# Odd layer of a two-layer decoder step: head normalisation and output projection as one block, fed by weights loaded ahead

## The chip, the cores and the metric

The kernel runs on one core of one Trainium2 chip, as one program. The metric is the device time of one execution in microseconds (us). The engines are TensorE (PE in the rows, with its weight loads as PEld), VectorE (DVE), ScalarE (ACT), GpSimd (POOL) and SyncE, whose queue (SPq) issues most of the DMA transfers. TensorE's granted clock is written as a share of full speed: 1.00 is 2.4 GHz and 0.50 is 1.2 GHz.

## The reference

The program is one inference step of two layers over 256 prompt tokens and 64 sample tokens (8 sequences of 8), 320 tokens in all, with a model width of 1024. All arithmetic is float32. The change lies in the mixer of the second (odd) layer:

```
y, s_new = rwkv7_scan(rh, wh, kh, vh, kk, ah, s_rwkv)         # mixer C, 8 heads x 64 = 512 columns
mu  = mean(y, axis=-1);  var = mean(square(y - mu), axis=-1)    # per head
y   = ((y - mu) * rsqrt(var + GN_EPS)).reshape(B, T, 512) * lnx_w + lnx_b
y   = y + (sum(rh * kh * r_k, axis=-1) * vh).reshape(B, T, 512) # the kernel's BON
y_c = y * g                                                     # the kernel's G
y_d = (retention output, normalised) * silu(gate_d)             # mixer D, 512 columns
out = dot(concatenate([y_c, y_d]), w_out)                       # w_out is 1024 x 1024
x   = x + g1 * out
```

After it come an adaptive RMS norm and the eight-expert feed-forward network with two experts for each token. The states of both mixers are outputs too (`rwkv_prompt`, `rwkv_sample`).

## The kernel before, in words

Activations lie transposed: columns of the model on the 128 partitions, the 320 tokens (TOK) along the free axis, so the width of 1024 is KT = 8 tiles of 128x320 and the 512 columns of mixer C are 4 such tiles, with two heads of 64 in each. PSUM is `PS`, 8 banks of 512 float32.

The program is a sequence of phases. Each is a block in which every engine has its own instruction list, with semaphores between them; at its end all engines meet at a barrier, and nothing of the next phase starts before it. In the odd layer the order is: `retention_phase` (mixer D, which leaves its result in tiles 4 to 7 of `Y`), `odd_keys_phase` (projections of mixer C; it loads `BO`, a block matrix of ones that sums over a head, and `PICK`, which copies a head's row back to its 64 partitions), `rwkv_chunks_phase` (the recurrence), `rwkv_output_and_residual` (the code that is changed), and `moe_phase` (the experts).

`rwkv_chunks_phase`. SyncE first issues two masks and eight loads of 128 KB for the sample states. When VectorE has written `UU`, SyncE stores it to DRAM (`scratch_u`, line 1719) and reads it back in another layout (line 1721). Only then can VectorE run the triangular solve, a strictly ordered chain of small instructions (lines 1985 and 1987). Its result makes a second trip through DRAM (lines 1723 and 1725), and TensorE waits for that at the first of eight recurrence steps. A step is 16 small matmuls for each of five products, with VectorE and ScalarE between them. TensorE's other work of the phase, before the steps, doesn't need the solve. At the end the states `SO` are stored: the sample states after step 6, the prompt state last (lines 1727 and 1729), and SyncE waits for both before the barrier.

`rwkv_output_and_residual` is two blocks. In `rwkv_output_phase` SyncE loads `BO` once more (as `BO2`) and then all of `w_out_odd`, 4 MB in five transfers (`Panels.early`). TensorE sums each head of `YT` (line 2043), VectorE centres and squares all four tiles at once as 128x1280, TensorE sums the squares (line 2047), and VectorE and ScalarE form the reciprocal root on 128x1280 and apply it, `lnx_w`, `lnx_b`, `BON` and `G`. The sums come out on all 128 partitions, each head's sum repeated 64 times. Then `project_phase` runs eight output tiles one after another. Each is 8 matmul calls (k = 0 to 7; the profile counts each float32 call as two instructions, line 413), and the first call of the first tile reads tile 0 of `Y`. VectorE adds each output tile to the residual `X` (`gated_residual`, lines 463 to 467), ScalarE squares it (line 201), and TensorE adds the squares into bank 7 for the next norm (`RootMean.add`, line 206) between the tiles, two tiles late.

Of the kernel before, what the change touches and what calls it, by code (L numbers as in the profile page):

```python
# [6 lines left out]
F32 = mybir.dt.float32  # L7
# [5 lines left out]
P = 128  # L13
# [70 lines left out]
def hybrid_step(nc, io, stop=None):  # L84
# [4 lines left out]
    def sb(name, shape, dt=F32):  # L89
        return stage[-1].enter_context(nc.sbuf_tensor(name, shape, dt))  # L90
# [9 lines left out]
    def uniq(name):  # L100
        names[0] += 1
        return f"{name}_{names[0]}"
# [876 lines left out]

    def rwkv_output_and_residual(YT, G, BON, Y):  # L980

        ring, tmp = Panels(io["w_out_odd"], 0, D, 2), sb(uniq("residual_tmp"), [P, NS])
        rwkv_output_phase(YT, G, BON, Y, ring.early)
        project_phase(io["w_out_odd"], 0, D, 2, Y, gated_residual(1, 0, tmp), False, ring, mean=RootMean(7, H))

    def swiglu_engines(R, RING, HT, T1, panel_in, up_done, down_done, silu_done, hid_done, acc_done):
# [431 lines left out]

    def odd_keys_phase(AR, BK, VS, G, BON, PEND, Y):

# [7 lines left out]
        WUP, GUP = sb("WUP", [P, W_MIX]), sb("GUP", [P, 2, W_MIX])  # L1428
        BO, PICK, RESET = sb("BO", [P, P]), sb("PICK", [P, 4, P]), sb("RESET", [P, TOK])
        LD, AA, KK, T4, T5 = (sb(n, [P, 4, TOK]) for n in ("LD", "AA", "KK", "T4", "T5"))  # L1430
# [248 lines left out]

    def rwkv_chunks_phase(AR, BK, VS, PEND, YT):  # L1680

# [7 lines left out]
        GM, ROWS = sb("GM", [64, 2, 64]), sb("sample_rows", [64, NB])  # L1689
        SO, ST = sb("SO", [P, 1 + NB, 4, HD]), sb("ST_c", [P, 1 + NB, 4, HD])  # L1690
        SN = SO[:, 1:]
        GE, BKN, VV = sb("GE", [64, NCH, NH, 64]), sb("BKN", [64, NCH, 512]), sb("VV", [64, NCH, 512])
# [18 lines left out]
        with nc.Block() as block:  # L1711
            @block.sync
            def _(sp):
                sp.dma_start(GM[:], io["chunk_mask"]).then_inc(masks_in, 16)
                sp.dma_start(ROWS[:], io["sample_rows"]).then_inc(masks_in, 16)
                for b in range(NB):
                    sp.dma_start(SN[:, b], io["state_rwkv"][b].rearrange("(i g) v k -> (g v) i k", g=2)).then_inc(states_in, 16)
                sp.wait_ge(m_out, 6)
                sp.dma_start(scratch_u.rearrange("q s t -> s q t"), UU[:]).then_inc(moved, 16)
                sp.wait_ge(moved, 16)  # L1720
                sp.dma_start(UB, scratch_u).then_inc(moved, 16)
                sp.wait_ge(solved, 1)
                sp.dma_start(scratch_w, WB_).then_inc(moved, 16)
                sp.wait_ge(moved, 48)
                sp.dma_start(UU[:], scratch_w.rearrange("q s t -> s q t")).then_inc(moved, 16)
                sp.wait_ge(so_out, 4)
                sp.dma_start(io["rwkv_sample"].rearrange("b (i g) v k -> (g v) b i k", g=2), SO[:, 1:]).then_inc(stored, 16)
                sp.wait_ge(so_out, 5)
                sp.dma_start(io["rwkv_prompt"].rearrange("o (i g) v k -> (g v) (o i) k", g=2), SO[:, 0]).then_inc(stored, 16)
                sp.wait_ge(stored, 32)  # L1730

# [190 lines left out]
            def _(act):  # L1922
# [14 lines left out]
                for s in range(STEPS):  # L1937
# [16 lines left out]
                    if s == 5 or s == 6:  # L1954
                        for n in range(2 * (s - 5), 2 * (s - 5) + 2):
                            act.wait_ge(so_turned, n + 1)
                            act.activation(SO[:, 1 + 2 * n:3 + 2 * n], PS[:, 6 + n % 2, :].rearrange("p (b i k) -> p b i k", b=2, i=4), ACT.Copy).then_inc(so_out, 1)
                act.wait_ge(so_turned, 5)
                act.activation(SO[:, 0], PS[:, 6, 0:256].rearrange("p (i k) -> p i k", i=4), ACT.Copy).then_inc(so_out, 1)

# [65 lines left out]

    def rwkv_output_phase(YT, G, BON, Y, early):

        BO, SQ = sb("BO2", [P, P]), sb("SQ_c", [P, 4, TOK])
        loaded, mean_mm, centred, var_mm, rs, rooted, chain_sem = (sem("g_" + n) for n in (  # L2030
            "loaded", "mean_mm", "centred", "var_mm", "rs", "rooted", "chain"))

        with nc.Block() as block:
            @block.sync
            def _(sp):
                sp.dma_start(BO[:], io["head_ones"]).then_inc(loaded, 16)
                early(sp)

            @block.tensor
            def _(pe):  # L2040
                pe.wait_ge(loaded, 16)
                for i in range(4):
                    mm = pe.matmul(PS[:, i, 0:TOK], BO[:], YT[:, i, :], start=True, stop=True)
                mm.then_inc(mean_mm, 1)
                pe.wait_ge(centred, 1)
                for i in range(4):
                    mm = pe.matmul(PS[:, 4 + i, 0:TOK], BO[:], SQ[:, i, :], start=True, stop=True)
                mm.then_inc(var_mm, 1)

            @block.scalar  # L2050
            def _(act):
                act.wait_ge(rs, 1)
                act.activation(SQ[:], SQ[:], ACT.Sqrt).then_inc(rooted, 1)

            @block.vector
            def _(dve):
                chain = Chain(dve, chain_sem)
                dve.wait_ge(mean_mm, 1)
                chain.link(dve.scalar_tensor_tensor(YT[:], PS[:, 0:4, 0:TOK], -1.0 / HD, YT[:], ALU.mult, ALU.add))
                dve.tensor_tensor(SQ[:], YT[:], YT[:], ALU.mult).then_inc(centred, 1)  # L2060
                dve.wait_ge(var_mm, 1)
                dve.tensor_scalar(SQ[:], PS[:, 4:8, 0:TOK], 1.0 / HD, GN_EPS, ALU.mult, ALU.add).then_inc(rs, 1)
                dve.wait_ge(rooted, 1)
                chain.link(dve.reciprocal(SQ[:], SQ[:]))
                chain.link(dve.tensor_tensor(YT[:], YT[:], SQ[:], ALU.mult))
                for i in range(4):
                    w, b = (VT[:, VOFF[name] + i:VOFF[name] + i + 1] for name in ("lnx_w", "lnx_b"))
                    last = dve.tensor_scalar(YT[:, i, :], YT[:, i, :], w, b, ALU.mult, ALU.add)
                chain.link(last)
                chain.link(dve.tensor_tensor(YT[:], YT[:], BON[:], ALU.add))  # L2070
                chain.link(dve.tensor_tensor(Y[:, 0:4, :], YT[:], G[:], ALU.mult))

# [838 lines left out]
    def run():  # L2911
# [20 lines left out]
        with ExitStack() as odd:  # L2932
# [10 lines left out]
            G, BON = sb("G_c", [P, 4, TOK]), sb("BON", [P, 4, TOK])  # L2943
            if done() or done() or phase(odd_keys_phase, AR, BK, VS, G, BON, PEND, Y):
                return
            YT = sb("YT", [P, 4, TOK])
            if phase(rwkv_chunks_phase, AR, BK, VS, PEND, YT) or phase(rwkv_output_and_residual, YT, G, BON, Y):
                return
# [133 lines left out]
```

## Time and profile before

| | us |
|---|---|
| median of 3 runs | 2298.69 (2294.56 to 2300.51) |
| profiled execution | 2293.76 |
| its span, first to last instruction | 2292.2 |
| TensorE busy | 1980.9 |
| VectorE busy | 587.9 |
| ScalarE busy | 402.2 |
| mean granted TensorE clock | 0.922 |

The busy times are sums over a span in which the work changes many times, so they say little about one stage. The stage that is changed lies between 1361.9 and 1438.3 us of the span; stretches of it are read one by one in the rows below.

### The profile page before, as it was taken

What the parts mean: (1) busy time and instruction counts of PE and PEld (TensorE: products, weight loads), DVE (VectorE), ACT (ScalarE), POOL (GpSimd) and SP (SyncE); (2) the same over time, 40 slices, a digit from 0 to 9 for tenths busy, and PEclk for the clock granted to TensorE, in tenths of its full rate; (3) what the DMA queues carried; (4) which work ended last, traced back from release to release, by engine and by line L of the source; (5) the groups of instructions that cost most, each with busy time, mean ns of one, the idle gap of its engine ahead of it and who ended that gap; (6) DMA issues with size and microseconds to landing.
All of it is one profiled execution on the core that took longest, in us unless ns stands there. A gap on an engine that the chain in (4) does not pass through costs nothing. (4 is left out here: it accounts for less than half of the span.)

```text
span 2292.2 us, 54953 instructions
## 1 busy us (share of the span) xinstructions
PE 1980.9 (86%) x24267; PEld 1370.0 (60%) x24267; DVE 587.9 (26%) x1474; ACT 402.2 (18%) x1101; POOL 71.6 (3%) x130
## 2 busy tenths in 40 slices
PE   6979577777689999989897786899999999999975
PEld 4755355555557777656566774666776676666633
DVE  2023244444520000123155533311112111111103
ACT  2004233333310000011132310211111111011102
POOL 0000010110000000000000000000010000000001
PEclk9998788998989999989998668999999999999987
DMA  8329699999582323085521030998999898879894
GB/s 266 128 75 387 191 342 279 340 329 277 207 293 74 110 74 128 0 282 183 155 74 33 13 90 7 344 394 328 372 383 373 334 367 329 326 275 382 332 408 168
DMA packets 265433, 541.59 MB, mean 236 GB/s; under 512 B 27509, under 2 KB 74674, under 8 KB 265196
## 3 DMA queue, kind: packets, MB, share of 16 engines
q1 hardware_dynamic: 250374, 490.26, 60.5%
q0 software_dynamic: 13088, 45.49, 5.8%
q8 instruction: 193, 3.16, 0.5%
q10 hardware_dynamic: 1734, 2.32, 0.4%
q14 instruction: 44, 0.36, 0.0%
HBM read 523.28 MB, written 14.75 MB: 235 GB/s over the span
## 5 line engine op out<-in xcount | busy, mean ns | idle before, releaser
L2461 PE MATMUL PS<-moe_ring,moe_X 128*32 128x256 f32 (+1 forms) x5760 | 310.2, 366 | 24.4 <-DMA moe_ring<-in_moe_w 18.1
L2461 PEld LDWEIGHTS PS<-moe_ring,moe_X 128*32 128x32 f32 x5760 | 192.2, 111 | 126.6 <-issue 19.1
L2481 PE MATMUL PS<-moe_ring,moe_HT 128*32 128x256 f32 x4224 | 258.0, 380 | 2.0 <-DVE moe_Y L2734 1.7
L1034 PE MATMUL PS<-H,ffn_ring 128*128 128x320 f32 x704 | 191.7, 436 | 3.5 <-ACT H L238 3.5
L2461 PE MATMUL PS<-moe_ring,H 128*32 128x256 f32 (+1 forms) x3456 | 184.8, 365 | 4.6 <-issue 4.6
L2481 PEld LDWEIGHTS PS<-moe_ring,moe_HT 128*32 128x32 f32 x4224 | 142.8, 111 | 66.0 <-issue 5.7
L1034 PEld LDWEIGHTS PS<-H,ffn_ring 128*128 128x128 f32 x704 | 135.0, 192 | 60.0 <-issue 4.9
L2616 ACT ACTIVATE moe_silu<-PS 128x128 f32<-128x128 f32 (+1 forms) x144 | 38.7, 269 | 659.0 <-PE PS L2461 659.0
L2461 PEld LDWEIGHTS PS<-moe_ring,H 128*32 128x32 f32 x3456 | 116.2, 111 | 63.7 <-issue 7.6
L413 PE MATMUL PS<-H,w_ring 128*128 128x320 f32 x512 | 144.9, 446 | 10.8 <-DMA w_ring<-in_w_in_even 5.6
L741 PE MATMUL PS<-ident,KV 128*128 128x128 f32 x832 | 119.5, 301 | 36.6 <-DMA KV<-in_cache_win_kv 22.7
L2716 DVE TENSOR_TENSOR moe_hid<-moe_silu,PS 128x128 f32<-128x128 f32 x120 | 34.5, 288 | 428.8 <-ACT moe_silu L2616 428.7
L741 PEld LDWEIGHTS PS<-ident,KV 128*128 128x128 f32 x832 | 101.4, 154 | 63.8 <-DMA KV<-in_cache_win_kv 27.0
L413 PEld LDWEIGHTS PS<-H,w_ring 128*128 128x128 f32 x512 | 99.8, 196 | 53.2 <-DMA w_ring<-in_w_in_even 5.7
L1045 PE MATMUL PS<-ffn_hidden,ffn_ring 128*128 128x320 f32 x352 | 94.9, 432 | 0.0
L823 DVE COPY KTT<-PS 128x512 f32<-128x512 f32 x104 | 71.4, 690 | 71.0 <-PE PS L741 70.7
L828 ACT ACTIVATE KTT<-PS 128x512 f32<-128x512 f32 x104 | 61.8, 597 | 156.8 <-PE PS L741 156.8
L2734 DVE TENSOR_TENSOR moe_Y<-moe_Y,PS 128x256 f32<-128x256 f32 x120 | 50.5, 421 | 151.0 <-PE PS L2481 151.0
L1204 PE MATMUL PS<-H,d_ring 128*128 128x320 f32 x256 | 79.1, 458 | 5.3 <-DMA d_ring<-in_w_in_odd 5.3
L1045 PEld LDWEIGHTS PS<-ffn_hidden,ffn_ring 128*128 128x128 f32 x352 | 66.9, 190 | 27.8
L1485 PE MATMUL PS<-H,c_ring 128*128 128x320 f32 (+1 forms) x240 | 69.4, 447 | 8.0 <-DMA c_ring<-in_w_in_odd 8.0
L1204 PEld LDWEIGHTS PS<-H,d_ring 128*128 128x128 f32 x256 | 49.4, 200 | 34.9 <-issue 12.4
(486 smaller groups left out, 2005.7 us busy)
## 6 DMA issues: line engine op xcount, KB each, us to landing
moe_ring<-in_moe_w SPq DMA_DIRECT2D x168, 1024.0 KB, 9.9
moe_ring<-in_moe_w SPq DMA_DIRECT2D x40, 2048.0 KB, 15.9
ada_ring<-in_ada_w SPq DMA_DIRECT2D x24, 2048.0 KB, 14.5
KV<-in_cache_win_kv SPq DMA_DIRECT2D x80, 512.0 KB, 16.2
KV<-in_cache_moba_kv SPq DMA_DIRECT2D x64, 512.0 KB, 14.4
KV<-in_cache_moba_kv POOLq DMA_DIRECT2D x64, 512.0 KB, 10.2
ffn_ring<-in_ffn_w SPq DMA_DIRECT2D x14, 2048.0 KB, 12.0
moe_ring<-in_moe_w SPq DMA_DIRECT2D x32, 512.0 KB, 7.6
```

Of the source, the lines that this page charges most:

```text
L413: last = pe.matmul(PS[0:width, banks[g % B], 0:TOK], RING[:, n % R, k, m:m + width], rhs[:, k, :], start=(k == 0), stop=(k == KT - 1))
L741: tr = pe.transpose(PS[:, KBANK[t % 3], i * P:(i + 1) * P], KV[:, j % SLOTS, s, x, 0, i * P:(i + 1) * P], ident[:])
L823: copy(KTT[:, j % 2, s, odd], PS[:, KBANK[t % 3], :].rearrange("p (i k) -> p i k", k=P)).then_inc(done, 1)
L828: return act.activation(out, in_, ACT.Copy)
L1034: mm = pe.matmul(PS[:, 2 * (f % 2) + w, 0:TOK], RING[:, (n + w) % R, k, m * P:(m + 1) * P], rhs[:, k, :], start=(k == 0), stop=(k == KT - 1))
L1045: mm = pe.matmul(PS[:, 4 + o, 0:TOK], RING[:, n % R, k, o * P:(o + 1) * P], HT[:, k0 + k, :], start=(k0 + k == 0), stop=(k0 + k == FT - 1))
L1204: mm = pe.matmul(PS[:, TILE[g % 2], 0:TOK], RING[:, n % R, k, m * P:(m + 1) * P], H[:, k, :], start=(k == 0), stop=(k == KT - 1))
L1485: mm = pe.matmul(PS[0:rows, g % 2, 0:TOK], RING[:, n % R, k, m * P:m * P + rows], H[:, k, :], start=(k == 0), stop=(k == KT - 1))
L2461: mm = pe.matmul(PS[32 * j:32 * j + 32, i % 2, 0:2 * w].rearrange("p (a n) -> p a n", a=2), X[:, k, UNIT * u:UNIT * (u + 1)], RING[:, slot ...
L2481: mm = pe.matmul(PS[32 * g:32 * g + 32, 3, 0:256], HT[:, i % 2, 32 * j:32 * j + 32], rows[:, 256 * g:256 * (g + 1)], start=(j == 0), stop= ...
L2616: act.activation(SIL[:, i % 2, 0:w], PS[:, i % 2, 0:w], ACT.Silu).then_inc(silu_done, 1)
L2734: last = dve.tensor_tensor(Y[:, buf, u, :], Y[:, buf, u, :], part, ALU.add)
```

## The change

`rwkv_output_phase` and the projection that followed it become one block, `OddOutput.run`.

- Weights. `w_out_odd` is held as two halves of 2 MB: `LOW` (the rows that meet the retention result, tiles 4 to 7 of `Y`) and `HIGH` (the rows that meet mixer C, tiles 0 to 3). `LOW` is loaded in `rwkv_chunks_phase`, issued by SyncE right after the sample states and ahead of the store of `UU`. `HIGH` is loaded at the start of the new block. `BO` and `PICK` stay in memory from `odd_keys_phase`, and the second load of `BO` is gone.
- Statistics. The four head sums of a kind go to four 32-row strips of one bank, so VectorE and ScalarE form means and reciprocal roots on one 128x320 tile; `PICK` matmuls spread them to 128 partitions, one call for each of the four tiles, and the wide steps are done tile by tile. ScalarE does the squaring. `lnx_b` is added to `BON` instead of to `YT`.
- Projection. TensorE opens output tiles 0 to 5 with their four retention calls each, in between the statistics. As each of the four mixer C tiles is ready it gives one call to each of the six open tiles. Tiles 6 and 7 follow whole. All `RootMean.add` calls come after the last tile.
- Store. The prompt state goes to a tile of its own, `SOP`, and its store is waited for at the end of the new block (`state_stored`).

The diff, cut to its core:

```diff
 rwkv_chunks_phase, SyncE
                     sp.dma_start(SN[:, b], io["state_rwkv"][b].rearrange("(i g) v k -> (g v) i k", g=2)).then_inc(states_in, 16)
+                ahead.load_retention_half(sp)
                 sp.wait_ge(m_out, 6)
                 sp.dma_start(scratch_u.rearrange("q s t -> s q t"), UU[:]).then_inc(moved, 16)
...
-                sp.dma_start(io["rwkv_prompt"]..., SO[:, 0]).then_inc(stored, 16)
-                sp.wait_ge(stored, 32)
+                sp.dma_start(io["rwkv_prompt"]..., SOP[:]).then_inc(ahead.state_stored, 16)
+                sp.wait_ge(stored, 16)
...
+        def load_retention_half(self, sp):
+            sp.dma_start(self.LOW[:], io["w_out_odd"][W_MIX:D].rearrange("(k p) n -> p k n", p=P)).then_inc(self.low_in, 16)
...
 OddOutput.run, TensorE (rwkv_output_phase and project_phase are gone)
+                    for i in range(4):
+                        mm = head_sums(i, 6, YT)
+                    mm.then_inc(summed, 1)
+                    pe.wait_ge(low_in, 16)
+                    retention_half(0)
+                    pe.wait_ge(means_set, 1)
+                    for i in range(2):
+                        spread(i, MEANS).then_inc(means_spread, 1)
+                    retention_half(1)
+                    pe.wait_ge(centred, 1)
+                    spread(2, MEANS).then_inc(means_spread, 1)
+                    pe.wait_ge(centred, 2)
+                    spread(3, MEANS).then_inc(means_spread, 1)
+                    retention_half(2)
+                    pe.wait_ge(centred, 3)
+                    for i in range(4):
+                        pe.wait_ge(squared, i + 1)
+                        mm = head_sums(i, 7, SQ)
+                    mm.then_inc(var_mm, 1)
+                    for g in range(3, OPEN):
+                        retention_half(g)
+                    pe.wait_ge(centred, 4)
+                    pe.wait_ge(inverted, 1)
+                    pe.wait_ge(high_in, 16)
+                    for i in range(2):
+                        spread(i, ROOTS).then_inc(roots_spread, 1)
+                    for i in range(4):
+                        if i < 2:
+                            pe.wait_ge(scaled, i + 1)
+                            spread(i + 2, ROOTS).then_inc(roots_spread, 1)
+                        pe.wait_ge(y_set, i + 1)
+                        for g in range(OPEN):
+                            rwkv_part(g, i)
+                    for g in range(OPEN, KT):
...
+                        retention_half(g)
+                        for i in range(4):
+                            rwkv_part(g, i)
+                    for k in range(KT):
+                        mean.add(pe, k)
...
 VectorE
+                    dve.tensor_scalar(MEANS[:], PS[:, 6, 0:TOK], -1.0 / HD, None, ALU.mult).then_inc(means_set, 1)
+                    for i in range(4):
+                        dve.wait_ge(means_spread, i + 1)
+                        dve.tensor_tensor(YT[:, i, :], YT[:, i, :], PS[:, SPREAD_BANK[i], 0:TOK], ALU.add).then_inc(centred, 1)
...
+                    dve.reciprocal(ROOTS[:], ROOTS[:]).then_inc(inverted, 1)
...
+                        dve.scalar_tensor_tensor(YT[:, i, :], PS[:, SPREAD_BANK[i], 0:TOK], w[:, i:i + 1], YT[:, i, :], ALU.mult, ALU.mult).then_inc(scaled, 1)
```

`head_sums` and `spread` are one matmul call each with 320 columns, `retention_half` is four calls, `rwkv_part` one.

## Rows read from the trace of the kernel before

**Rows 1.** Stretches: length, busy time (instructions) by engine, PEclk, DMA share, GB/s.

```profile
1293.00:1346.70 53.70, 53.69 (x825) 51.15 (x827) 15.52 (x37) 11.84 (x23) 0.00 (x0) 0.50 0.01 2
1346.70:1357.00 10.30, 8.95 (x236) 8.04 (x233) 3.04 (x9) 3.52 (x7) 0.00 (x0) 1.00 0.34 78
...
1363.70:1392.00 28.30, 8.07 (x16) 4.82 (x16) 18.59 (x11) 1.27 (x1) 0.00 (x0) 0.62 0.48 147
1392.50:1398.00 5.50, 5.44 (x11) 3.55 (x12) 0.00 (x0) 0.00 (x0) 0.00 (x0) 0.51 0.00 0
1398.00:1432.30 34.30, 34.30 (x163) 22.71 (x165) 5.88 (x21) 3.29 (x7) 0.00 (x0) 1.00 0.00 1
...
1438.30:2292.20 853.90, 786.66 (x14939) 527.27 (x14939) 145.95 (x440) 109.49 (x377) 34.71 (x53) 0.97 0.91 343
```

**Rows 2.** Two recurrence steps, same view and columns as rows 1.

```profile
1329.00:1338.20 9.20, 9.20 (x148) 8.64 (x146) 4.38 (x10) 0.86 (x2) 0.00 (x0) 0.50 0.01 2
...
1347.10:1352.50 5.40, 5.14 (x147) 4.78 (x146) 1.78 (x5) 2.06 (x4) 0.00 (x0) 1.00 0.01 3
```

**Rows 3.** Timeline of the changed stage: start, length, engine, line, [idle before <-releaser].

```profile
1353.24 0.39 SPq L1727 DMA_DIRECT2D out_rwkv_sample<-SO  x1
...
1358.97 0.39 SPq L1729 DMA_DIRECT2D out_rwkv_prompt<-SO  x1
1361.94 0.35 SPq L2036 DMA_DIRECT2D BO<-in_head_ones  x1
1361.96 1.28 ACT L2053 ACT_TABLE_LOAD   x1 [3.02 <-PEq L2907]
...
1363.69 4.14 PE L2043 MATMUL PS<-YT,BO 128*128 128x320 f32 x8 [5.18 <-DMA BO<-in_head_ones]
...
1377.74 8.15 DVE L2064 RECIPROCAL SQ_c<-SQ_c 128x1280 f32<-128x1280 f32 x1 [1.34 <-ACT SQ_c L2053]
...
1418.14 4.57 PE L413 MATMUL PS<-Y,w_ring 128*128 128x320 f32 x16
...
1432.21 0.48 PE L206 MATMUL PS<-H,ones 128*32 128x80 f32 x16
...
1433.29 0.47 ACT L201 ACTIVATE H<-X 128x320 f32<-128x320 f32 x1 [4.31 <-DVE X L467]
```

**Rows 4.** Timeline of the recurrence phase around the two trips through DRAM.

```profile
1238.19 0.50 SPq L1719 DMA_DIRECT2D scratch_u<-UU  x1
...
1245.73 0.15 DVE L1985 TENSOR_TENSOR solve_scratch<-solve_scratch 80x1 f32<-80x1 f32 x1 [2.65 <-DMA solve_scratch<-scratch_u]
...
1293.01 5.32 PE L1804 MATMUL PS<-VV,UU 32*32 32x64 f32 x48 [12.70 <-DMA UU<-scratch_w]
```

**Rows 5.** DMA, 1236.5 to 1246.5: GB/s in 40 equal slices; issues, KB, us to landing.

```profile
GB/s 34 12 9 14 32 186 252 151 228 241 225 246 205 179 162 137 135 133 132 124 169 44 0 0 0 0 0 164 213 115 426 279 115 0 66 0 0 0 0 0
...
scratch_u<-UU SPq DMA_DIRECT2D x1, 320.0 KB, 4.2
solve_scratch<-scratch_u SPq DMA_DIRECT2D x1, 320.0 KB, 3.2
```

**Rows 6.** DMA, 1360 to 1395, columns as in rows 5.

```profile
GB/s 132 0 0 77 202 303 333 283 274 289 309 296 325 379 386 386 389 386 222 28 0 0 0 0 0 0 0 0 0 0 0 0 0 0 0 0 0 0 0 0
...
w_ring<-in_w_out_odd SPq DMA_DIRECT2D x1, 2048.0 KB, 11.4
```

**Rows 7.** DMA issues, 1352 to 1361.5: the two stores of the states.

```profile
out_rwkv_sample<-SO SPq DMA_DIRECT2D x1, 1024.0 KB, 6.5
out_rwkv_prompt<-SO SPq DMA_DIRECT2D x1, 128.0 KB, 1.9
```

**Rows 8.** Groups by form, 1100 to 1230: count, busy us, mean ns, idle before.

```profile
L1398 DVE RECIPROCAL d_tmp<-d_tmp 128x320 f32<-128x320 f32 x1 | 2.2, 2152 | 4.7 <-ACT d_tmp L1334 4.7
...
L1403 DVE TENSOR_TENSOR Y<-Y,PS 128x320 f32<-128x320 f32 x4 | 1.9, 487 | 2.8 <-PE PS L1287 2.6
...
L1527 PE MATMUL PS<-T,BO 128*32 128x320 f32 x8 | 0.7, 445 | 0.0
```

More of the change, by code:

```diff
@@ L978, in even_output_and_dense @@
         dense.run()
[L980 to L984, printed above, removed]
     def swiglu_engines(R, RING, HT, T1, panel_in, up_done, down_done, silu_done, hid_done, acc_done):
@@ L1417, in _, with odd_keys_phase @@
                 ada.scales(dve, chain, 3)
-    def odd_keys_phase(AR, BK, VS, G, BON, PEND, Y):
+    def odd_keys_phase(AR, BK, VS, G, BON, PEND, Y, BO, PICK):
         R, ORDER = 2, (12, 13, 14, 4, 5, 6, 7, 0, 1, 2, 3, 8, 9, 10, 11)
@@ L1428, in odd_keys_phase @@
         WUP, GUP = sb("WUP", [P, W_MIX]), sb("GUP", [P, 2, W_MIX])
-        BO, PICK, RESET = sb("BO", [P, P]), sb("PICK", [P, 4, P]), sb("RESET", [P, TOK])
+        RESET = sb("RESET", [P, TOK])
         LD, AA, KK, T4, T5 = (sb(n, [P, 4, TOK]) for n in ("LD", "AA", "KK", "T4", "T5"))
@@ L1678, in _, with rwkv_chunks_phase @@
                 dve.tensor_tensor(BON[:], PS[:, 4:8, 0:TOK], v, ALU.mult)
-    def rwkv_chunks_phase(AR, BK, VS, PEND, YT):
+    def rwkv_chunks_phase(AR, BK, VS, PEND, YT, SOP, ahead):
         NQ, NPC, PACKS, STEPS = NCH * NH, SEQ // CH, NS // CH, SEQ // CH
@@ L1689, in rwkv_chunks_phase @@
         GM, ROWS = sb("GM", [64, 2, 64]), sb("sample_rows", [64, NB])
-        SO, ST = sb("SO", [P, 1 + NB, 4, HD]), sb("ST_c", [P, 1 + NB, 4, HD])
-        SN = SO[:, 1:]
+        SO, ST = sb("SO", [P, NB, 4, HD]), sb("ST_c", [P, 1 + NB, 4, HD])
+        SN = SO
         GE, BKN, VV = sb("GE", [64, NCH, NH, 64]), sb("BKN", [64, NCH, 512]), sb("VV", [64, NCH, 512])
@@ L1726, in _ @@
                 sp.wait_ge(so_out, 4)
-                sp.dma_start(io["rwkv_sample"].rearrange("b (i g) v k -> (g v) b i k", g=2), SO[:, 1:]).then_inc(stored, 16)
+                sp.dma_start(io["rwkv_sample"].rearrange("b (i g) v k -> (g v) b i k", g=2), SO[:]).then_inc(stored, 16)
                 sp.wait_ge(so_out, 5)
-                sp.dma_start(io["rwkv_prompt"].rearrange("o (i g) v k -> (g v) (o i) k", g=2), SO[:, 0]).then_inc(stored, 16)
-                sp.wait_ge(stored, 32)
+                sp.dma_start(io["rwkv_prompt"].rearrange("o (i g) v k -> (g v) (o i) k", g=2), SOP[:]).then_inc(ahead.state_stored, 16)
+                sp.wait_ge(stored, 16)
             @block.gpsimd
@@ L1956, in _ @@
                             act.wait_ge(so_turned, n + 1)
-                            act.activation(SO[:, 1 + 2 * n:3 + 2 * n], PS[:, 6 + n % 2, :].rearrange("p (b i k) -> p b i k", b=2, i=4), ACT.Copy).then_inc(so_out, 1)
+                            act.activation(SO[:, 2 * n:2 * n + 2], PS[:, 6 + n % 2, :].rearrange("p (b i k) -> p b i k", b=2, i=4), ACT.Copy).then_inc(so_out, 1)
                 act.wait_ge(so_turned, 5)
-                act.activation(SO[:, 0], PS[:, 6, 0:256].rearrange("p (i k) -> p i k", i=4), ACT.Copy).then_inc(so_out, 1)
+                act.activation(SOP[:], PS[:, 6, 0:256].rearrange("p (i k) -> p i k", i=4), ACT.Copy).then_inc(so_out, 1)
             @block.vector
@@ L2025, in _ @@
                         sample_states(2 * (s - 3))
[L2027 to L2071, printed above, removed]
@@ L2943, in run @@
             G, BON = sb("G_c", [P, 4, TOK]), sb("BON", [P, 4, TOK])
-            if done() or done() or phase(odd_keys_phase, AR, BK, VS, G, BON, PEND, Y):
+            BO, PICK = sb("BO", [P, P]), sb("PICK", [P, 4, P])
+            if done() or done() or phase(odd_keys_phase, AR, BK, VS, G, BON, PEND, Y, BO, PICK):
                 return
-            YT = sb("YT", [P, 4, TOK])
-            if phase(rwkv_chunks_phase, AR, BK, VS, PEND, YT) or phase(rwkv_output_and_residual, YT, G, BON, Y):
+            YT, SOP = sb("YT", [P, 4, TOK]), sb("SOP", [P, 4, HD])
+            output = OddOutput(odd)
+            if phase(rwkv_chunks_phase, AR, BK, VS, PEND, YT, SOP, output) or phase(output.run, YT, G, BON, Y, BO, PICK):
                 return
```

74 lines of the change are left out of this document (added).

## The prediction

> **What bounds the kernel now.** First the stretches [rows 1]. The experts run from 1438.3 us to the end, with TensorE busy 786.7 of 853.9 us, and load nothing before the barrier in front of them. So the change can shift that part, not shorten it, and what counts is how early the barrier comes. The changed stage shows what is to be had. From 1363.7 to 1392.0 TensorE works 8.1 of 28.3 us and VectorE 18.6: the statistics bind. From 1392.5 to 1432.3 TensorE is busy without a gap: the projection binds. The two don't overlap, although half of the projection (the retention tiles) needs nothing of the statistics.
>
> Then the timeline of the stage [rows 3]. VectorE's reciprocal alone is 8.15 us on 128x1280, and TensorE begins only at 1363.7, after 5.2 us of idleness that ends with the load of the ones matrix.
>
> Last the phase ahead, as the load of LOW is put there [rows 4]. VectorE waits 2.65 us for the first trip through DRAM and begins the solve at 1245.73; TensorE waits 12.7 us for the second trip and begins the steps at 1293.0. Between the two VectorE has one dependent chain, and after it the steps follow without a gap. Whatever delays the first trip delays everything behind it by the same time.
>
> **The new block on TensorE, worked out.** One call with 320 columns: 16 recorded instructions, which are 8 calls, take 4.57 us at 2.4 GHz [rows 3], so 0.571 us. A spread by PICK has the same form, 128x128 weights and 320 columns, so the same price; four sums in four strips run side by side, 8 instructions in 0.7 us [rows 8]. The block has 64 projection calls as before and 8 spreads, 72 x 0.571 = 41.1 us, and two sets of sums, 1.4 us: 42.5 us if it never waits. The old sums (two sets of about 4.1 us each, rows 3 has the first) go.
>
> Does it wait? I follow the order in the diff.
> - Means. VectorE needs about 0.5 us for a 128x320 step out of PSUM [rows 8]; the retention half of tile 0 is 4 x 0.571 = 2.3 us and hides it.
> - Centring. Tiles 1 and 2 of the spreads are 0.6 us each and each centring 0.5; the retention halves of tiles 1 and 2 (2.3 us each) lie beside them, and ScalarE's squares, 0.47 us each [rows 3], end some 1.1 us after the fourth spread, within the 2.3 us. No wait.
> - Root. From the second sums: VectorE 0.5, ScalarE 0.5, VectorE's reciprocal 2.15 [rows 8], with handovers 3.4 us. The retention halves of tiles 3 to 5 are 6.8 us. Covered with 3.4 us to spare; without the cover it would cost the whole 3.4.
> - ScalarE's table for the square root, 1.28 us [rows 3], stood at the start of the phase before. It will come after the last square and has some 2.4 us until the variance is set. I cost it at nothing; uncovered it is 1.28.
> - Scaling. Spread 0, then scale, add and multiply on VectorE, three steps of 0.5 us: TensorE waits some 0.6 us for the first tile. After that a tile costs VectorE 1.6 us and TensorE six calls, 3.4 us, so TensorE binds.
> - Tiles 6 and 7 take bank 6 and bank 0. The first is free when all is scaled, the second after the first residual addition, 4.5 us earlier than needed.
> - HIGH, 2 MB: the whole 4 MB ran from about 1363 to 1377, at up to 389 GB/s [rows 6]. HIGH alone should land 7 to 8 us after the start and is first read at 20. Nothing.
> - The moved mean calls: two take 0.48 us, so seven after the last tile at most 1.7, while TensorE waits anyway for the last square, which ended 1.5 us after the last tile [rows 3]. Nothing, or 0.2; what they took between the tiles is left out of the 4.57 already.
>
> 42.5 + 0.6 = 43.1 us.
>
> **Clock.** At the first dense stretch of this form the granted clock was 0.51 for 5.5 us before it rose [rows 1]. Half of 5.5 us is lost there; the new block too starts after a pause, so I add 2.7 us. The ends: nothing, if the clock has not yet fallen, and all 43 us of work at 1.2 GHz (a rival). 45.8 us.
>
> **Its start.** Before, SyncE waited for the prompt store: issued 1358.97, landed 1.9 us later, 1360.9; the next phase began at 1361.94, so the barrier takes 1.1 us [rows 3, 7]. Now it waits for the sample store only. It was issued at 1353.24 and landed 6.5 us later [rows 3, 7], at 1359.7. The new block starts at 1360.8, and the wait for the ones matrix, 1.7 us more, is gone. The prompt store is waited for at the end of the new block, 40 us late, at no cost.
>
> So the last projection matmul ends at 1360.8 + 45.8 = 1406.6 instead of 1432.3: **25.7 us earlier**. The 6.0 us from there to the experts (last square, root, spread, barrier) stay.
>
> **The load of LOW.** Queued behind it on SyncE is the store of UU, and behind that the read back, the solve and the steps. The store was issued at 1238.19, when its data had been ready, so it was SyncE's queue that held it; any issue time in front adds fully. Its data ran at some 130 GB/s until 1242 right behind those of the sample states [rows 5]. If the transfers of one queue run in order, 2.1 MB at 386 GB/s [rows 6] come in between: 5.4 us, and 0.2 for the changeover. The rows speak for that order: the 2 MB panel that was issued last landed only 11.4 us after its issue, when all 4 MB were through [rows 6]. If they shared the engines instead, the store's 2.5 us would be stretched to twice that and the read back would meet the rest of LOW; about the same sum. The ends are 1.0 us (only SyncE's issue, twice the 0.50 us of the store's [rows 4]) and 7.5 us (LOW at 280 GB/s, the rate of the first panels). I take **5.6 us later**, and the 47.3 us of the solve and the second trip, and the steps behind them, move with it. Nothing else in the phase is late: TensorE's earlier products have over 12 us in hand, and the sample states are ahead of LOW.
>
> On this the Trainium skill (DMA: Bandwidth & Descriptors, "Queues, rings and completion order") says that each DMA engine takes the descriptors of one ring in order, though their writes may finish out of order. That speaks against the place where the load is put and lowers the chance of rival A. The trace agrees as far as the order of landing shows it; the sum doesn't use the rule.
>
> **Sum.** -25.7 + 5.6 = -20.1 us. Profiled execution: 2293.76 - 20.1 = 2273.7. The median of the runs is 4.9 us above that execution, so 2298.69 - 20.1 = **2278.6 us**, 0.9% faster.
>
> **Rivals.**
> - A. LOW costs only its issue: 1.0 instead of 5.6 us, 2274.0. For it: a different layout could spread unlike the panels. Against it: the DMA engines were busy from 1237.7 to 1242 without a gap [rows 5]. 0.07.
> - B. The recurrence loses its clock. It ran at 1.2 GHz for 53.7 us, although TensorE was busy throughout, and at 2.4 GHz for the last 10.3 us [rows 1]; a step is 9.2 us at the low level and 5.4 at the high one [rows 2]. Moved by 5.6 us, it may not rise: 1.8 steps x 3.8 = 6.8 us, 2285.4. What makes it rise isn't seen in the rows, as the last step but one that stayed low has 148 matmuls, and the one that ran high 147 [rows 2]. 0.13.
> - C. The same point, other way: it rises one step earlier, 3.8 us, 2274.8. 0.08.
> - D, the slower side. TensorE stays at 1.2 GHz in the whole new block, as it did for 53.7 us in the recurrence: 42.5 us more for 42.5 us of work, of which 2.7 are counted, so +39.8 and 2318.4. It becomes no gain when the block spends 2 x (20.1 + 2.7) = 46 us at the low level. Against it: the same calls rose after 5.5 us [rows 1], and the block is denser than the old stage. 0.03.
> - E. The block doesn't overlap as written: the root and scaling chain stays on the path because VectorE or ScalarE is held by an order I have not seen, and TensorE waits the 6.8 us that the three retention halves should cover: 2285.4. For it: the old stage had VectorE busy 18.6 us [rows 1], and the new chain hands over at seven places. Against it: the wide steps shrink to a quarter and there are 3.4 us to spare. 0.05.
>
> The Trainium skill (TensorE: Matmul & The Clock Gate, Part 1) says that the gate isn't started by the kernel, so that the point where the clock rises differs from run to run. One execution can't show that; by this rule B and C would come and go between the runs of one kernel, each with the price worked out above.
>
> **How the numbers follow.** My forecast (2272 to 2285 by itself, from 1 to 7.5 us for LOW and from 0 to 6 us of low clock beyond the start) has 0.64. B and E at 2285.4 with LOW at 7.5 give 2287, and with them the scatter of the runs, 3 us to either side of a median; A and C together give 2270. The range is 2267 to 2290, which leaves out D and the joins of several. A measurement of this kernel tells about 0.3% from no change, 6.9 us, so 2291.8 is the border. Of D all lies beyond it; of B with everything else at its bad end a little. Faster 0.94, within 0.3% 0.03, slower 0.03.
>
> **What would show it.** In the new trace: the first instruction of the solve at about 1251.3 instead of 1245.7, with the wait for the read back near 8 us; the steps' start at 1298.6; a block of TensorE work with a gap under 1 us before the first mixer C call and none after; the inverse of the roots ready about 3 us before TensorE asks; from the last step to the last projection call 48 us instead of 74. The prediction is wrong if the solve starts before 1248, if the low clock lasts over 12 us in the block, if TensorE has a wait of over 2 us there, or if the number of steps at 0.50 changes.

## The result, and the profile after

The change makes the kernel 1.5% faster, by more than I had forecast. In the first comparison (four runs of each) the median fell from 2299.6 to 2261.4 us, ratio 0.9846 (95% interval 0.9819 to 0.9873): 38 us, where I had said 20, and below the low end of my range. The same kernel compared again on three other occasions gave 0.9866 (0.9838 to 0.9894), 0.9882 (0.9847 to 0.9918), and twice on the last, 0.9907 (0.9877 to 0.9937) and 0.9899 (0.9871 to 0.9926). So part of the miss is the change and part the measurement; the experiments take them apart, except for 4.9 us that stay open.

The profiled execution took 2264.28 us, its span is 2262.7. The stretches of it that answer to rows 1, same columns:

```profile
1292.60:1346.60 54.00, 54.00 (x831) 51.44 (x832) 15.52 (x37) 11.84 (x23) 0.00 (x0) 0.50 0.01 2
1346.60:1357.00 10.40, 8.78 (x230) 7.87 (x227) 3.32 (x10) 3.52 (x7) 0.00 (x0) 0.99 0.37 85
1360.55:1363.60 3.05, 3.05 (x12) 1.44 (x13) 0.49 (x1) 0.00 (x0) 0.00 (x0) 0.50 0.60 162
1363.60:1403.50 39.90, 39.47 (x152) 26.54 (x150) 17.62 (x43) 6.93 (x13) 0.00 (x0) 1.00 0.10 41
1403.50:1408.60 5.10, 2.63 (x73) 2.10 (x72) 1.73 (x5) 0.74 (x2) 0.00 (x0) 0.95 0.02 3
1408.60:2262.70 854.10, 791.97 (x14939) 527.48 (x14939) 145.96 (x440) 109.46 (x377) 34.72 (x53) 0.96 0.91 343
```

The 28.3 us in which TensorE was busy 8.1 and the 39.8 us of projection [rows 1] have become one stretch of 42.95 us in which TensorE is idle for 0.4 us. The experts take 854.1 us against 853.9. The recurrence (the first two rows) looks as it did.

TensorE in the new block, the timeline that answers to rows 3 (start, length, line, [idle before]):

```profile
1360.55 1.30 PE L2055 MATMUL PS<-YT,BO 128*32 128x320 f32 x8 [2.32 <-PEq L2991]
1361.77 3.35 PE L2062 MATMUL PS<-Y,wo_retention 128*128 128x320 f32 x8
1364.96 1.24 PE L2058 MATMUL PS<-head_means,PICK 128*128 128x320 f32 x4
...
1372.19 6.73 PE L2062 MATMUL PS<-Y,wo_retention 128*128 128x320 f32 x24
1378.75 1.24 PE L2058 MATMUL PS<-head_roots,PICK 128*128 128x320 f32 x4
1380.17 0.81 PE L2058 MATMUL PS<-head_roots,PICK 128*128 128x320 f32 x2 [0.18 <-DVE YT L2146]
1381.22 3.50 PE L2066 MATMUL PS<-Y,wo_rwkv 128*128 128x320 f32 x12 [0.25 <-DVE Y L2149]
...
1394.78 2.32 PE L2062 MATMUL PS<-Y,wo_retention 128*128 128x320 f32 x8
1396.94 2.32 PE L2066 MATMUL PS<-Y,wo_rwkv 128*128 128x320 f32 x8
1399.09 2.32 PE L2062 MATMUL PS<-Y,wo_retention 128*128 128x320 f32 x8
```

The starts of the last three pieces lie 2.16 and 2.15 us apart: four calls in 2.155, so 0.539 us for one. And the other engines while the roots are formed:

```profile
1370.47 1.28 ACT L2121 ACT_TABLE_LOAD   x1
...
1372.40 0.49 DVE L2140 TENSOR_SCALAR head_roots<-PS 128x320 f32<-128x320 f32 x1 [1.26 <-PE PS L2055]
1372.93 0.47 ACT L2121 ACTIVATE head_roots<-head_roots 128x320 f32<-128x320 f32 x1 [1.17 <-DVE head_roots L2140]
1373.43 2.15 DVE L2142 RECIPROCAL head_roots<-head_roots 128x320 f32<-128x320 f32 x1 [0.54 <-ACT head_roots L2121]
```

The inverse is there at 1375.6, and TensorE asks for it at 1378.7, 3.1 us later. The table load lies in ScalarE's pause.

What the load of LOW did, in the recurrence phase (answers to rows 4; the last bracket is VectorE's wait for the read back):

```profile
1231.31 0.51 SPq L2031 DMA_DIRECT2D wo_retention<-in_w_out_odd  x1
1231.86 0.50 SPq L1714 DMA_DIRECT2D scratch_u<-UU  x1
...
1242.29 0.33 SPq L1716 DMA_DIRECT2D solve_scratch<-scratch_u  x1
...
1245.39 0.15 DVE L1980 TENSOR_TENSOR solve_scratch<-solve_scratch 80x1 f32<-80x1 f32 x1 [8.81 <-DMA solve_scratch<-scratch_u]
```

and the transfers, 1230 to 1255, as in rows 5:

```profile
GB/s 182 26 185 160 138 261 347 419 374 419 426 393 269 380 223 225 138 13 4 0 0 203 288 46 0 0 0 13 0 0 0 0 0 0 0 26 0 0 0 0
...
scratch_u<-UU SPq DMA_DIRECT2D x1, 320.0 KB, 10.4
solve_scratch<-scratch_u SPq DMA_DIRECT2D x1, 320.0 KB, 3.0
```

The store of UU lands 10.4 us after its issue instead of 4.2 [rows 5], and VectorE waits 8.81 us instead of 2.65 [rows 4].

The start of that phase is at 1223.4 here and at 1230.3 in the first profile of before, so the spans differ by 6.9 us before anything that was changed. For all comparisons below I therefore use four lengths, each between issues on SyncE's queue:

- **ready**: from the phase's first load to the store of UU
- **solve**: from that store to the store of the solution
- **steps**: from 4.25 us after the issue of the second read back (TensorE begins the steps 4.25 to 4.5 us after it) to the store of the prompt state
- **block**: from that store to the first load of the experts' phase

Together with the second trip, which takes 6.9 us in every profile, they are the **stage**.

### The profile page after: what moved, and what is told of

Same layout as the page of the kernel before. It is cut to its first block and busy times, and to the rows that moved or that the text cites. A ratio compares the mean times of both kernels' runs of the same rounds, so it can differ in the third digit from the quotient of the medians.

```text
span 2262.7 us, 54990 instructions
## 1 busy us (share of the span) xinstructions
PE 1977.8 (87%) x24283; PEld 1363.1 (60%) x24283; DVE 581.3 (26%) x1486; ACT 402.9 (18%) x1105; POOL 71.6 (3%) x130
## 5 line engine op out<-in xcount | busy, mean ns | idle before, releaser
L2545 PE MATMUL PS<-moe_ring,moe_X 128*32 128x256 f32 (+1 forms) x5760 | 317.4, 368 | 25.8 <-DMA moe_ring<-in_moe_w 17.3
L2545 PEld LDWEIGHTS PS<-moe_ring,moe_X 128*32 128x32 f32 x5760 | 196.6, 111 | 130.3 <-issue 25.7
L413 PE MATMUL PS<-H,w_ring 128*128 128x320 f32 x512 | 145.0, 446 | 10.8 <-DMA w_ring<-in_w_in_even 5.8
```

The lines of the kernel that those rows point to most:

```text
L413: last = pe.matmul(PS[0:width, banks[g % B], 0:TOK], RING[:, n % R, k, m:m + width], rhs[:, k, :], start=(k == 0), stop=(k == KT - 1))
L2545: mm = pe.matmul(PS[32 * j:32 * j + 32, i % 2, 0:2 * w].rearrange("p (a n) -> p a n", a=2), X[:, k, UNIT * u:UNIT * (u + 1)], RING[:, slot ...
```

## Experiments

The two first profiles stand beside 16 experiments, copies of both kernels among them. Each was profiled once and run 6 to 12 times, beside 17 to 23 runs of the kernel before on the same occasion. Lengths in us:

| | ready | solve | steps | block | stage | median, us | ratio to before (95%) |
|---|---|---|---|---|---|---|---|
| before, first profile | 7.9 | 47.9 | 66.0 | 79.3 | 208.0 | | |
| before_again | 7.0 | 47.9 | 70.4 | 79.1 | 211.3 | 2292.8 | 1.0001 (0.9983 to 1.0020) |
| before_3 | 7.8 | 47.7 | 66.0 | 79.3 | 207.8 | 2296.5 | 0.9994 (0.9967 to 1.0020) |
| before_4 | 7.9 | 47.7 | 65.9 | 79.2 | 207.7 | 2294.2 | 0.9989 (0.9962 to 1.0016) |
| before_5 | 8.2 | 47.7 | 65.9 | 79.3 | 207.9 | 2286.8 | 0.9989 (0.9964 to 1.0014) |
| after, first profile | 8.4 | 53.8 | 66.1 | 50.0 | 185.2 | 2261.4 | 0.9846 (0.9819 to 0.9873) |
| after_again | 8.4 | 54.1 | 66.0 | 51.5 | 186.9 | 2263.0 | 0.9866 (0.9838 to 0.9894) |
| after_3 | 7.8 | 54.3 | 66.0 | 51.5 | 186.6 | 2268.7 | 0.9882 (0.9847 to 0.9918) |
| after_4 | 7.9 | 54.2 | 66.1 | 49.9 | 185.0 | 2265.2 | 0.9907 (0.9877 to 0.9937) |
| after_5 | 8.5 | 53.6 | 66.2 | 50.0 | 185.2 | 2265.5 | 0.9899 (0.9871 to 0.9926) |
| before_load | 8.9 | 54.0 | 66.0 | 79.0 | 214.8 | 2304.1 | 1.0033 (1.0006 to 1.0061) |
| low_late | 7.8 | 48.0 | 66.0 | 51.5 | 180.2 | 2258.3 | 0.9847 (0.9821 to 0.9874) |
| low_late_2 | 7.9 | 47.9 | 65.9 | 51.4 | 180.0 | 2262.8 | 0.9858 (0.9821 to 0.9896) |
| low_late_3 | 7.4 | 48.0 | 66.2 | 49.9 | 178.4 | 2260.4 | 0.9884 (0.9857 to 0.9911) |
| low_in_block | 7.4 | 47.6 | 66.2 | 58.3 | 186.5 | 2267.4 | 0.9888 (0.9863 to 0.9914) |
| no_open | 8.2 | 54.0 | 66.2 | 58.9 | 194.3 | 2277.9 | 0.9918 (0.9889 to 0.9947) |
| warm_wait | 7.4 | 48.1 | 63.4 | 49.8 | 175.5 | 2264.0 | 0.9872 (0.9834 to 0.9910) |
| warm_steps | 8.0 | 48.0 | 70.9 | 50.0 | 183.9 | 2261.6 | 0.9868 (0.9814 to 0.9922) |

**How much is the change, and how much scatter?** Both kernels unchanged, on several occasions.

before_again: 

> The kernel before, unchanged, as a null. The profiled executions of before and after differ by 29.5 us, of which 22.8 us lie between the start of the recurrence phase and the start of the experts, and 6.9 us ahead of the odd layer, in instructions that the change doesn't touch; the medians of the runs differ by 38. Theory S (scatter): executions of one and the same kernel differ by several us in stages whose clock or DMA waits vary; this copy gives 2294 to 2306 and its stretch ahead of the output projection of the even layer (630.8 us in the first profile of before) varies by 5 us or more from profile to profile. Theory T (a systematic shift ahead of the change): the stretch stays within 1 us of 630.8.

after_again: 

> The changed kernel, unchanged. Theory S: the gain over the kernel before is 23 us (the stages by the two profiles), and with more rounds the ratio comes to 0.990, between 0.987 and 0.993. Theory T: the stretch ahead of the even layer's output projection stays at 623.8 and the gain comes to about 30 us, ratio 0.987. Theory C (the recurrence, by its position, has its clock raised more often in the changed kernel): gain 35 us or more, ratio 0.984, and a profile whose recurrence takes some 4 us less for each step that has moved to the high level, with the stage still at 22.8 when the recurrence is taken out.

before_3: 

> The kernel before, a third profile. By the stages of the profiles so far the change is worth 22 to 26 us (the block 28.5 less, the solve 6.1 later), by the medians of the runs 30. Theory S (scatter, and the sum of the stages is right): the recurrence takes 66 us in most executions of before as of the changed kernel, and the ratio of the changed kernel moves toward 0.990. Theory C (the clock): before's recurrence often fails to rise, as in before_again (70.4 us), where the changed kernel's did not in five profiles; then this profile has 69 us or more in the recurrence, or before_4's has.

before_4: 

> The kernel before, a fourth profile, as before_3: the recurrence at 66 us by theory S, 69 us or more in one of the two by theory C.

after_3: 

> The changed kernel, a third profile and ten more runs. Block 50 to 51.5 us, from the store of UU to the end of the solve 54 us, recurrence 66 us, in all 185 to 187 us from phase start to the experts. Theory S: ratio to before 0.988 to 0.992. Theory C, or a gain outside the stage that the profiles don't show: 0.984 to 0.987.

after_4: 

> The changed kernel, a fourth profile. If the difference between runs and profiles is chance: stage 185 to 187 us, time outside the stage between 2077 and 2090 us as in the other profiles, and a ratio of 0.988 to 0.991. If there is a gain outside: the profile's time outside the stage below 2077 us, and a ratio of 0.984 to 0.987.

after_5: 

> The changed kernel, a fifth profile: the same two cases as after_4.

before_5: 

> The kernel before, a fifth profile: stage 207.7 to 211.3 us, recurrence at 66 us as in three of four, and a ratio to before of 1 within 0.2%.

The stage is 208.5 us in the mean of five profiles of before and 185.8 in five of the changed kernel: 22.7 us. The profiled spans differ in the mean by the same 22.7 (2289.7 and 2267.0). The runs by themselves scatter with a standard deviation of 6.6 us before and 6.3 us after. before_again's runs were expected at 2294 to 2306 us and came at 2284 to 2300. On the four occasions the means differ by 37.3 (4 runs of the changed kernel), 28.9 (6), 24.9 (6) and 24.9 (12), over all by 27.6 with a standard error of 1.3 if the runs are independent. The first occasion, the only one with four runs of before, was the far one. Outside the stage the five profiles of each kernel take 2081.2 us in the mean, before and after alike.

Theory C falls: the clock rose late in the recurrence in one of five profiles of before (before_again) and in none of five of the changed kernel, and that is worth 0.7 us in the mean of the steps. Theory T falls: the phase of the even layer's output projection starts at 621.7 to 637.8 us in the profiles of the changed kernel and at 624.4 to 636.3 in those of before. In the two profiles that lie farthest apart that scatter is waiting for cache pages ahead of it. TensorE's two longest waits for pages from 250 to 640 us, in total, times and longest; first in after_4 (start of that phase 621.7), then in after_again (637.8):

```profile
PE PS L741 <- DMA KV<-in_cache_win_kv: 17.3, 7, 4.4
...
PE PS L741 <- DMA KV<-in_cache_moba_kv: 9.5, 3, 8.4
```

```profile
PE PS L741 <- DMA KV<-in_cache_win_kv: 30.4, 9, 6.2
...
PE PS L741 <- DMA KV<-in_cache_moba_kv: 15.1, 6, 8.8
```

That is 26.8 against 45.5 us in one and the same kernel, 18.7 us more of waiting for a start that is 16.1 us later. What remains between 22.7 by the stages and 27.6 by the runs, 4.9 us, is open: without the first occasion the runs give about 26, and on the last two 24.9. The ratios of after_3, after_4 and after_5 lie where chance was expected to put them; after_again's, 0.9866, lies just outside, where Theory T had it. One sign stood on the other side: after_4's profile took 2072.9 us outside the stage, below the 2077 that was to mean a gain there. But before_4 and before_5, which lack the change, took 2075.7 and 2076.1, so it doesn't tell the cases apart. I find no stretch in which the changed kernel gains the 4.9 us.

**The load ahead.** low_late moves one line:

```diff
                     sp.dma_start(SN[:, b], ...).then_inc(states_in, 16)
-                ahead.load_retention_half(sp)
                 sp.wait_ge(m_out, 6)
                 sp.dma_start(scratch_u..., UU[:]).then_inc(moved, 16)
                 sp.wait_ge(moved, 16)
                 sp.dma_start(UB, scratch_u).then_inc(moved, 16)
+                ahead.load_retention_half(sp)
```

> The changed kernel with one move: the load of LOW is issued after the store of UU and its read back, when the queue has nothing else for 40 us. My theory (the load in front of the store delays the solve by its transfer): the first instruction of the solve comes 6 us earlier relative to the phase's start (15.4 instead of 21.9 us after it), the experts begin 6 us earlier, and the time falls by 6 us against the changed kernel, ratio to the kernel before lower by 0.0026. Rival A (the load costs its issue only): less than 1.5 us. The solve is a chain of small instructions on VectorE and may be slowed by the load's writes; then part of the 6 us comes back.

low_late_2: 

> The changed kernel with LOW issued after the read back, again, beside the changed kernel on one chip: 6 us less than the changed kernel by the stages (180 against 186 us), so a ratio to before that is lower by 0.0026. If only its issue had been in the way: within 1.5 us.

low_late_3: 

> The changed kernel with LOW issued after the read back, a third time: stage 180 us, 6 us less than the changed kernel beside it, ratio to before lower by 0.0026 than that of after_4 and after_5.

The solve length is back at 48.0, 47.9 and 48.0 us, and the stage is 179.5 in the mean, 6.3 less than the changed kernel's. In the runs of the same occasions it is 5.1, 6.8 and 3.8 us less in the mean. Each of these three comparisons of runs is good to some 3 to 4 us. My theory holds, rival A is refuted, and the load's writes don't slow the solve by more than 0.2 us. VectorE's wait and the issues in low_late:

```profile
1234.70 0.50 SPq L1713 DMA_DIRECT2D scratch_u<-UU  x1
1238.91 0.33 SPq L1715 DMA_DIRECT2D solve_scratch<-scratch_u  x1
1239.29 0.43 SPq L2031 DMA_DIRECT2D wo_retention<-in_w_out_odd  x1
1242.42 0.15 DVE L1980 TENSOR_TENSOR solve_scratch<-solve_scratch 80x1 f32<-80x1 f32 x1 [2.73 <-DMA solve_scratch<-scratch_u]
```

LOW now goes out behind both transfers of the first trip; the wait of 2.73 us is that of before (2.65). This kernel beats both, by 1.2 to 1.5% against before.

before_load is the other side, the load without its use (and a wait for it at the end of the phase, where it has long landed):

```diff
                     sp.dma_start(SN[:, b], ...).then_inc(states_in, 16)
+                sp.dma_start(LOW[:], io["w_out_odd"][W_MIX:D].rearrange("(k p) n -> p k n", p=P)).then_inc(low_in, 16)
                 sp.wait_ge(m_out, 6)
```

> The kernel before with one addition: a load of the same 2 MB into a tile that nobody reads, issued by SyncE ahead of the store of UU. The load ahead by itself. My theory: the time from the issue of the store to its landing grows from 4.2 to 10.4 us, the solve starts 6.2 us later and the kernel is 6 us slower (ratio 1.0027); the stretch from the recurrence phase's start to the experts' is 214 to 218 us. Theory C: that the recurrence stands 6 us later makes its clock rise more often; then the kernel is less than 3 us slower, or faster, and the profile shows fewer steps at the low level than the five to six of before.

Solve 54.0 us, stage 214.8, ratio 1.0033: as I expected. The steps are at 66.0, so in this profile the later place of the recurrence did nothing to its clock. In its trace:

```profile
1242.34 0.51 SPq L1719 DMA_DIRECT2D wo_extra<-in_w_out_odd  x1
1242.90 0.50 SPq L1721 DMA_DIRECT2D scratch_u<-UU  x1
1253.56 0.33 SPq L1723 DMA_DIRECT2D solve_scratch<-scratch_u  x1
```

The store is through 10.7 us after its issue, as in the changed kernel (10.4 to 10.8 in its five profiles).

low_in_block loads LOW at the start of the new block, ahead of HIGH:

```diff
 OddOutput.run, SyncE
+                    self.load_retention_half(sp)
                     sp.dma_start(HIGH[:], ...).then_inc(high_in, 16)
```

> The changed kernel with LOW loaded at the start of the new block ahead of HIGH, so nothing is loaded ahead. My theory: the recurrence phase is 6 us shorter, and TensorE waits in the new block for LOW, which lands some 8 us after the block's start, 6.5 us after the head sums; the means are ready by then. HIGH lands at 14 us and is asked for at 26. So the two cancel and the time is within 2 us of the changed kernel: the load ahead, at the place where it was put, gains nothing. Rival: the load ahead is worth its 6.5 us in full, and this kernel is 6.5 us slower than the changed one.

Solve 47.6, block 58.3, stage 186.5 against 185.8; the two cancel, as expected. In the runs it is 2.6 us slower in the mean than after_again beside it (2266.6 and 2264.0), within the scatter. Its new wait stands in the block:

```profile
1365.70 4.63 PE L2062 MATMUL PS<-Y,wo_retention 128*128 128x320 f32 x8 [6.54 <-DMA wo_retention<-in_w_out_odd]
```

6.54 us, where I had said 6.5. So loading ahead, where it was put, bought nothing. Put behind the read back it is worth 7.0 us of stage (186.5 against 179.5).

**The overlap.** no_open has the retention halves in one piece behind the statistics:

```diff
-                    pe.wait_ge(low_in, 16)
-                    retention_half(0)
...
-                    retention_half(1)
...
-                    retention_half(2)
...
-                    for g in range(3, OPEN):
-                        retention_half(g)
                     pe.wait_ge(centred, 4)
                     pe.wait_ge(inverted, 1)
+                    pe.wait_ge(low_in, 16)
+                    for g in range(OPEN):
+                        retention_half(g)
```

> The changed kernel without the overlap: the six retention halves come after the inverse of the roots, in one piece; the narrow statistics, the loads and everything else stay. My theory: the statistics alone take some 11 us from the block's start to the inverse, then 6 x 2.15 = 13 us of retention halves follow, so the root spreads start 24 us after the block's start instead of 18.2: 6 us later, and 1 to 2 us more for a clock that rises later, as TensorE has gaps. The stretch from the recurrence phase's start to the experts' is 192 to 195 us (186 with the overlap, 208 to 211 before). So of the 28 us by which the block itself got shorter, 20 are the narrow statistics, the entry and the moved mean calls, and about 7 are the overlap. Rival: the overlap is the main part, and this kernel loses 14 us or more.

The block is 58.9 us, 8.3 more than the 50.6 of the changed kernel's mean; stage 194.3, in the range. TensorE in it:

```profile
1367.27 1.29 PE L2055 MATMUL PS<-YT,BO 128*32 128x320 f32 x8 [2.34 <-PEq L2988]
1369.17 4.63 PE L2058 MATMUL PS<-head_means,PICK 128*128 128x320 f32 x8 [0.60 <-DVE head_means L2129]
...
1379.00 15.59 PE L2062 MATMUL PS<-Y,wo_retention 128*128 128x320 f32 x48 [3.39 <-issue]
```

From the first sums to the inverse 11.7 us, of which 3.4 are the root's pause, and then 15.6 instead of 13 us for the six halves: those start at a granted clock of 0.50 again after the pause. So of the block's 28.7 us some 8 are the overlap. The other 20.4 are what no_open still has against before. Its trace and that of before divide them: 2.8 us from the prompt store to the first sum, 0.95 us behind the last projection call, and 16.6 us between the two (68.5 to 51.9), which hold the narrow statistics, the wide steps tile by tile, and the moved mean calls. No run takes these last three apart.

**The clock of the recurrence.** Rivals B and C of the prediction hang on it. warm_wait is low_late with one line more, warm_steps with two; the identity products go to a bank that is overwritten later.

```diff
                     if s == 0:
+                        keep_busy(pe, 3, 56)
                         pe.wait_ge(moved, 64)
...
                     samples_first(s)
+                    keep_busy(pe, 3, 3)          # warm_steps alone
                     pe.wait_ge(u_set, s + 1)
```

> The changed kernel with LOW loaded late (as in low_late) and 56 calls of a 128x128 identity product on TensorE, into a bank that is free, between the first products of the recurrence and the wait for the second trip through DRAM. They fill 12 of the 12.7 us in which TensorE waits. Question: does the recurrence run at 1.2 GHz because it starts after a pause, or because its small matmuls don't hold the clock? If the pause, the eight steps start at the high level and take 5.4 us each instead of 9.1: up to 24 us less than low_late (180 us from phase start to the experts: 156). If the small matmuls don't hold it, the clock falls within the first step or two and the gain is under 6 us.

> warm_wait with three more identity calls in each recurrence step, ahead of the wait for ScalarE's copy. If the small matmuls don't hold the clock, 128x128 work in each step may: then all steps run at the high level and cost 5.4 us plus at most 0.6 for the calls, about 6, and the stretch is near 160 us. If neither holds it, the added calls cost 1.3 us a step at the low level and the kernel is 5 to 10 us slower than warm_wait.

warm_wait, stretches as in rows 1: the identity calls, the first 3.5 us of the steps, and the rest.

```profile
1275.00:1288.20 13.20, 13.20 (x131) 13.09 (x128) 8.09 (x11) 0.28 (x1) 0.00 (x0) 1.00 0.27 51
1288.20:1291.70 3.50, 3.50 (x69) 3.29 (x68) 0.00 (x0) 1.61 (x3) 0.00 (x0) 0.99 0.02 5
1291.70:1339.40 47.70, 47.70 (x771) 45.33 (x768) 15.52 (x37) 10.23 (x21) 0.00 (x0) 0.50 0.01 2
1339.40:1351.00 11.60, 9.87 (x249) 8.88 (x245) 3.57 (x10) 3.52 (x7) 0.00 (x0) 0.94 0.41 93
```

The steps start at 2.4 GHz and fall to 1.2 after 3.5 us, with TensorE busy all the time. So it isn't the pause ahead of them that keeps the recurrence slow. The other case of the expectation, that matmuls of 32 and 64 rows don't hold the clock, fits this fall and not the end: the last steps are made of the same products and run at 2.4 GHz, here for most of the last 11.6 us, in the kernel before for 10.3 us [rows 1, 2], and TensorE is busy for less of that time (9.87 of 11.60 us). What makes the clock fall and rise within the recurrence is not shown. warm_wait gains 2.6 us in the steps (63.4 against 66.0), and its ratio isn't to be told from low_late's. warm_steps is worse in the profile (steps 70.9 us), since three identity calls in a step don't hold it either (granted clock 0.51 from 1294.0 to 1345.5 us); its runs scatter from 2251 to 2281 us, so they decide nothing.

## Why the prediction was wrong, step by step

- **The median.** Forecast 2278.6, measured 2261.4 at first, 2265.6 in the mean of 28 runs. Two steps failed: the size of the block's term, which is the next point, and "the scatter of the runs, 3 us to either side of a median" in the range. The miss of 17.2 us is made of 2.6 by the stage (-22.7 against my -20.1), 5.6 by a base that was too high (the three runs of before had their median at 2298.7, the 109 runs of before on these four occasions have a mean of 2293.1), 4.2 by the first four runs of the changed kernel, which came out below the mean of its 28, and the open 4.9. From my base the stage's -22.7 alone would have given 2276.0, well inside the range; the scatter and the open part put the result outside. With a standard deviation of 6.5 us a median of four runs is good to some 4 us. Twice that in place of my 3, below the 2270 of rivals A and C, would have put the low end at 2262, and from a base of 2293.1 at 2256.
- **The block and its start:** forecast -25.7, measured 79.25 to 50.58 in the means of five profiles, -28.7. This is the mis-sized term, by 3.0 us, and the main part is the price of a call. It is 0.539 us, not 0.571: I had divided the row of 16 instructions [rows 3] by 8, and its length runs to the end of the last one; the distance between starts is the price. 72 calls make 2.3 us. The tail is 5.1 instead of 6.0, as its last product runs at the high level now (1.12 us instead of 2.00), which I had taken to stay. The low clock lasted 3.1 us in the three profiles with a block of 49.9 to 50.0 and 6.2 in the two with 51.5, in the mean 4.3 (2.2 us lost, not 2.7). With the shorter waits (0.2) that is 3.9; the 0.9 us by which it is more than 3.0 are not worked out. after_again has the longer stretch, in the columns of rows 1:

```profile
1374.59:1380.80 6.21, 6.21 (x18) 3.42 (x19) 0.49 (x1) 0.00 (x0) 0.00 (x0) 0.50 0.81 290
```

- **No waits in the block:** right. TensorE waits 0.18 and 0.25 us for the first mixer C tile (I said 0.6), the inverse comes 3.1 us early (3.4), HIGH lands 7.8 us after its issue (7 to 8), the table load is hidden.
- **The start:** right. 1.8 us from the prompt store to the block, 3.0 before.
- **The load of LOW:** right in kind, 5.6 forecast, 6.2 measured (54.0 against 47.8), and the issue adds 0.4 in "ready". The Trainium skill (DMA: Bandwidth & Descriptors, "Queues, rings and completion order") has each engine take the descriptors of a ring in order. low_late and before_load agree with it: the store behind the load lands 6.2 to 6.6 us later than the 4.2 of before, the store ahead of it not at all. By the sharing that the prediction left possible, the store's 2.5 us would have been stretched to twice that and the read back slowed. The store came 6.2 us later, and the read back takes 3.0 us against 3.2, so the traces speak for the order. One sign of being wrong was met by the letter: the solve starts at 1245.39, before 1248. That is because the whole phase starts 6.9 us earlier in this profile; from the phase's start it is 21.95 us against 15.39.
- **Rivals.** A is refuted. B, a clock that rises late, came once in five profiles of before (before_again, 4.4 us) and never in the changed kernel; C never. D: the block was at 2.4 GHz for 39.9 of 42.95 us. E: the price of a missing overlap is 8.3 us (I said 6.8), and it didn't occur. The rule of the Trainium skill (TensorE: Matmul & The Clock Gate, Part 1) that the point where the clock rises differs from run to run agrees with blocks of 49.9 and 51.5 us, after 3.1 and 6.2 us at the low level, in one and the same kernel.

## What to carry to other kernels

A load that is issued early isn't free because its data aren't needed yet: look at what stands behind it on the same queue, and put it behind the last transfer that somebody waits for. Here the line's place was worth 6.3 us, nearly all of the 7.0 that loading ahead had to give. Take the price of a matmul from the distance of starts in a long stretch, and before setting a range, ask how much one execution differs from the next in stretches that the change doesn't touch; three runs don't tell.

## What the runs showed of the hardware that I had not expected

- TensorE was busy for 54.0 us without a gap and stayed at 1.2 GHz, with matmuls on 32 or 64 rows; started at 2.4 GHz after 12.8 us of 128x128 products, the same work fell back after 3.5 us. Yet in the first profile of before the last 10.3 us of the same work ran at 2.4 GHz, with TensorE busy for 8.95 of them [rows 1]. How busy the row says the engine is doesn't tell the clock, and the size of the matmuls alone doesn't either.
- A 320 KB store behind a 2 MB load on one queue landed 10.4 to 11.0 us after its issue in seven profiles, and 4.1 to 4.2 us after it without that load in front.
